# Issuing the first weight loads once the first half of x has landed

## What was changed

SyncE issues both halves of x as before, and then waits for the semaphore of the first half before it issues any piece of the weights. ScalarE's issues (the halo and the parameters) and everything else stay as they are.

```diff
@@ -284,6 +284,8 @@
             for h in range(2):
                 cols = slice(HALF * h, HALF * h + HALF)
                 sp.dma_start(x_sb[:, cols], x_own[:, cols]).then_inc(x_loaded[h], 16)
+
+            sp.wait_ge(x_loaded[0], 16)
             for n in range(N_PIECES):
                 if n == PIECE_KV:
                     sp.dma_start(kv_piece[:], w_stream[n]).then_inc(kv_loaded, 16)
```

## What the kernel has to compute

```python
h = _layer_norm(jnp.concatenate([meta, x], axis=1), ln0_g, ln0_b)
proj = x @ w_in                     # x is h here; 1024 x 7424
(a_b, a_c, a_h, a_z, q, k, v, b_z, c_u, c_z, g_logit) = jnp.split(proj, IN_SPLITS, axis=-1)
y_a = a_b * _causal_depthwise_conv(a_c * a_h, conv_w) * jax.nn.silu(a_z)
y_b = _sliding_sink_attention(q, k, v, sinks) * jax.nn.silu(b_z)
y_c = _multiscale_pool(c_u, pool_w, pool_scale) * jax.nn.silu(c_z)
gates = jax.nn.sigmoid(g_logit + b_gate).reshape(Bn, L, N_BRANCH, D_MODEL)
merged = (gates[:, :, 0] * (y_a @ w_br_a) + gates[:, :, 1] * (y_b @ w_br_b)
          + gates[:, :, 2] * (y_c @ w_br_c))
out = merged @ w_out
return _layer_norm(ALPHA * x + out, ln_g, ln_b)
```

## Where the time went without the edit

| | |
|---|---|
| time before, median of 2 | 187.96 us (186.16 to 189.76) |
| the profiled execution's own time | 188.71 us |
| its span, slowest core (core 3) | 186.9 us |
| spans of the 8 cores | 183.2 to 186.9 us |
| PE busy (matmuls) | 148.7 us, 80% |
| DVE busy (VectorE) | 141.6 us, 76% |
| POOL busy (GpSimd) | 108.2 us, 58% |
| ACT busy (ScalarE) | 88.0 us, 47% |
| DMA, read from HBM | 42.25 MB, 229 GB/s over the span |

### One profiled run, no edit

How to read it: one execution, slowest core, us unless ns; L and a number is a source line. 1 busy time by engine, 2 the same in 40 slices (tenths; PEclk the granted TensorE clock), 3 DMA queues, 4 the chain that set the end, 5 groups by cost and what they waited for, 6 DMA issues and landing times.

```text
span 186.9 us, 2080 instructions; the slowest of 8 cores (183.2 to 186.9 us)
## 1 busy us (share of the span) xinstructions
PE 148.7 (80%) x764; PEld 123.7 (66%) x764; DVE 141.6 (76%) x150; ACT 88.0 (47%) x90; POOL 108.2 (58%) x56
## 2 busy tenths in 40 slices
PE   6869999999306999999966699658999861998940
PEld 6769999997205878888744488433688641787730
DVE  0677605219999129974699999989999999879894
ACT  2062000447740395599991192391588507284000
POOL 8000750269790079939799059379699971988000
PEclk9987999999975699999999799997899996599996
DMA  6899999999911999995977286666977847000003
GB/s 154 215 310 337 324 347 324 320 337 349 337 70 39 305 282 333 338 324 219 310 282 274 100 288 237 275 226 228 293 254 289 294 139 300 14 0 4 0 0 114
DMA packets 6955, 42.92 MB, mean 230 GB/s; under 512 B 936, under 2 KB 1320, under 8 KB 1952
## 3 DMA queue, kind: packets, MB, share of 16 engines
q1 hardware_dynamic: 6560, 42.30, 67.5%
q10 hardware_dynamic: 384, 0.48, 0.9%
HBM read 42.25 MB, written 0.52 MB: 229 GB/s over the span
## 4 chain that ended last, share of the span: by engine, by line
DVE 41%; PE 27%; ACT 10%; DMA 10%; issue 9%; DVEq 0%; ACTq 0%
DVE w_lo L568 12%; PE PS L802 11%; DMA raw<-w_stream 7%; ACT w_hi L410 7%; PE PS L786 7%; DVE y_lo L573 4%; PE PS L823 3%; PE PS L906 3%; DVE xh_sb L618 3%; DMA x_sb<-x_own 3%; DVE pooledT L652 3%; DVE yT_a L592 3%; DVE probs L694 2%; DVE yT_a L594 2%; ACT probs L465 2%
## 5 line engine op out<-in xcount | busy, mean ns | idle before, releaser
L370 POOL TENSOR_TENSOR w_lo<-raw,w_hi 128x1024 fp32r<-128x1024 f32 x32 | 96.6, 3040 | 47.5 <-ACT w_hi L410 47.5
L568 DVE TENSOR_TENSOR w_lo<-raw,w_hi 128x1024 fp32r<-128x1024 f32 x32 | 59.6, 1873 | 24.7 <-ACT w_hi L410 23.8
L410 ACT ACTIVATE w_hi<-raw 128x2048 fp32r<-128x2048 f32 x32 | 60.7, 1910 | 25.1 <-DMA raw<-w_stream 14.4
L802 PE MATMUL PS<-w_hi,h_hi 128*128 128x512 f32 x88 | 39.1, 444 | 15.2 <-DVE w_lo L568 15.2
L802 PE MATMUL PS<-w_hi,h_lo 128*128 128x512 f32 x88 | 37.0, 420 | 0.0
L802 PE MATMUL PS<-w_lo,h_hi 128*128 128x512 f32 x88 | 36.7, 417 | 0.0
L802 PEld LDWEIGHTS PS<-w_hi,h_hi 128*128 128x128 f32 x88 | 18.2, 207 | 21.5 <-issue 17.8
L786 PE MATMUL PS<-hT,raw 128*128 128x130 f32 (+1 forms) x192 | 24.0, 290 | 0.0
L786 PEld LDWEIGHTS PS<-hT,raw 128*128 128x128 f32 x192 | 23.9, 202 | 0.0
L802 PEld LDWEIGHTS PS<-w_lo,h_hi 128*128 128x128 f32 x88 | 18.0, 204 | 4.4
L802 PEld LDWEIGHTS PS<-w_hi,h_lo 128*128 128x128 f32 x88 | 18.0, 205 | 4.0 <-issue 0.4
(11 more groups left out here) (146 smaller groups left out, 192.5 us busy)
## 6 DMA issues: line engine op xcount, KB each, us to landing
raw<-w_stream SPq DMA_DIRECT2D x38, 1024.0 KB, 7.9
kv_piece<-w_stream SPq DMA_DIRECT2D x1, 1024.0 KB, 12.7
x_sb<-x_own SPq DMA_DIRECT2D x2, 256.0 KB, 5.7
xh_sb<-x_halo ACTq DMA_DIRECT2D x1, 320.0 KB, 4.8
pool_wt<-pool_w SPq DMA_DIRECT2D x1, 256.0 KB, 13.3
out<-res SPq DMA_DIRECT2D x1, 256.0 KB, 2.1
out<-res ACTq DMA_DIRECT2D x1, 128.0 KB, 2.1
out<-res SPq DMA_DIRECT2D x1, 128.0 KB, 2.0
```

Of the source, the lines that this page charges most:

```text
L370: g.tensor_tensor(w_lo[:, s % SPLIT_SLOTS, part], raw[:, raw_slot(n), part], w_hi[:, s % SPLIT_SLOTS, part].bitcast(F32), ALU.subtract).th ...
L410: s.activation(w_hi[:, i % SPLIT_SLOTS, :], raw[:, raw_slot(n), :], ACT.Copy).then_inc(w_hi_ready, 1)
L568: v.tensor_tensor(w_lo[:, i % SPLIT_SLOTS, 0:LO_DVE], raw[:, raw_slot(n), 0:LO_DVE], w_hi[:, i % SPLIT_SLOTS, 0:LO_DVE].bitcast(F32), ALU. ...
L802: last = mm(PS[:, bank(group), :], a[:, k, :], w_view[w][:, k, :], start=first and k == 0 and p == 0, stop=end and k == K_PIECE - 1 and p ...
```

## Forecast, written ahead of the run

The prediction took the layer norm and weight stream chains to bound the kernel where the change acts. It summed 187.96 + 0.6 (lost stream) - 0.2 (earlier products) = 188.4 us, range 186.2 to 190.4 us.

## On the chip

Slower: a run takes 1.4% more time than it did.

The changed kernel took 190.45 us (median of 11 executions) against 188.14 us before (median of 10). The ratio is 1.014, with a 95% interval of 1.010 to 1.018. So it is 2.3 us slower, where the prediction had 188.4 us, 0.4 us above the 187.96 us it started from, and it is just outside the predicted range of 186.2 to 190.4 us.

The account below looks back on a forecast made before the run.

Parts of the forecast that it names:

- The weight stream bounds this part, and its delay goes on to the end: Early weight stream: DMA engines 98 to 99% busy past 50 us; 0.3 to 0.9 us lost goes on to the end.
- x, alone on the engines, would land at about 4.3 us: Kernel start: without weights beside them, x and halo (0.83 MB) need until about 4.3 us; first products about 1.4 us earlier.
- the sum: Whole kernel: 187.96 us plus 0.6 for the stream, minus 0.2 for earlier products, gives 188.4 us.
- The stream loses 0.1 to 0.3 MB, 0.3 to 0.9 us: Weight stream before about 5.3 us: 0.1 to 0.3 MB no longer moved, costing 0.3 to 0.9 us at 321 GB/s.
- An earlier norm would bring little: Layer norm and first products: about 1.4 us earlier, mostly off the path; only 0.2 us counted as gain.
- The way to the other side: Start of weight queue: x hardly earlier, queue 3.9 us later, nothing taken back, 191.9 us; slower by over 2%: chance 0.07.

## Review

### Why the prediction was right or wrong

The main cause of the loss is a hole in the weight stream. The change leaves nothing queued behind x while SyncE waits for it. The DMA engines fall idle when x is in, and by 24 us 0.65 MB less have arrived on the mean of the cores (5.90 against 6.55 MB), about 2.0 us of the stream, which bounds this part of the kernel. ScalarE's first rounding of a weight piece comes at 35.98 instead of 33.84 us and the time is 2.3 us longer (190.45 against 188.14 us). One core of each pair of neighbours bears most of it: the four that received next to nothing from 7 to 8 us end at 187.1 us on their mean, their neighbours at 185.4 us, and the cores of the kernel before at 184.9 us. That it is the hole is shown by letting just one piece of 1 MB out ahead of the wait: all other pieces wait for x as in the change, and the kernel took 189.5 us, 1.005 times the time before (0.999 to 1.011), on a chip where the change took 193.8 us. Making the hole 3.1 us longer made that 197.15 us, 3.3 us more. On the first chip itself the cause is read from the trace.

**The weight stream bounds this part, and its delay goes on to the end.** Right as to the mechanism, not as to its being passed on whole. Rates from 30 to 40 us are the same before and after (321 and 329 GB/s on core 3), and no byte is made up between 24 and 40 us. But of the delay of 2.1 us at the first rounding 1.1 us are left at VectorE's third difference, and the mean core ends 1.3 us later (0.75 us on the six cores at the same clock as before). The 2.3 us of the time are those of the slowest core; that they come so near to 2.0 us of stream is partly luck.

**x, alone on the engines, would land at about 4.3 us instead of 5.8, and the products start 1.4 us sooner.** Wrong, and the step that failed: it let the weights start too early in the sum and made their loss too small. x's first half was used at 6.12 us against 6.09 us before, on the mean of the cores, and the first product came 0.33 us sooner. The weights had not been what held x back on the mean of the cores. The halo, with the parameters behind it, was: in the one execution with both issued behind x's first half, that half was used at 3.68 us, against 6.05 us in the changed kernel on the same chip. And of the 1.14 MB that had come in by 7 us before the change, at most 0.87 MB were x, the halo and the parameters (so much stands there after the change on the five cores that have no weights yet), so the weights that the early issue let in were 0.27 MB or more, which the change gave up without speeding x.

**The stream loses 0.1 to 0.3 MB, 0.3 to 0.9 us.** Right mechanism, mis-sized term, as it rests on the step before: it measured 0.65 MB and 2.0 us, where the sum had 0.6 us. Two things were left out. The start was taken as 5.3 us, while SyncE issued at 6.04 us on the mean and core 0, with its issue at 6.31 us, received nothing at all from 7 to 8 us. And the stream, once begun, ran behind for another 8 us (2.37 against 2.60 MB from 12 to 20 us); why is not settled.

**An earlier norm would bring little.** Right as far as it was tried. It came only 0.36 us sooner (9.14 against 9.50 us), so the change itself says little; but with the halo behind x the norm was 4.6 us later than in the changed kernel on the same chip, and that kernel took 190.55 us in one execution, no more than the changed kernel's 193.84. Its weights were issued 2.4 us sooner, so this bounds what a norm is worth and does not price it.

**The way to the other side: x hardly earlier, the queue 3.9 us late, nothing taken back, 191.9 us.** This was nearer to what happened than the sum. x was no earlier and the queue began 4.4 us later (6.04 against 1.65 us). But only about half of that was lost, since in the kernel before, too, x and the halo had most of the transfers until about 6 us. Weight traffic given up, not the delay of the issue, is the loss.

**What a second chip adds.** There the change cost 5.1 us (188.71 to 193.84 us), at a granted clock of 0.80 instead of 0.91. The first rounding slipped by 2.9 us, VectorE's second difference by 2.3 us and its third by 4.8 us (49.9 to 54.7 us). On core 0 the later pieces kept GpSimd busy just when VectorE had six small convolution steps to do, which took 5.66 us instead of 1.98 us; on the mean of the cores they took 2.4 us more. On the first chip these steps met GpSimd already in the kernel before. Its VectorE, core 0:

```profile
48.22 1.93 DVE L592 TENSOR_SCALAR yT_a<-uT,par 128x128 f32<-128x128 f32 x1
...
50.96 2.25 DVE L592 TENSOR_SCALAR yT_a<-uT,par 128x128 f32<-128x128 f32 x1
```

The difference of 4.8 us is thus the late stream (2.3 us of it) and this meeting (2.4 us), which grew with the later pieces: one core of that execution had no meeting and ended at 182.6 us, the others at 187.5 us or later, and with one piece let out ahead of the wait the six steps took 4.1 us on the mean of the cores, between the 3.3 us of the kernel before and the 5.75 us of the changed one. What decides at either clock whether the two meet was not isolated. That small steps of VectorE grow while GpSimd works is what the Trainium skill states on the page "SBUF — State Buffer", section "SBUF: two separate sides": the two share one pair of ports, which a GpSimd instruction needs, and a VectorE instruction too if it has two inputs there (against a GpSimd instruction that reads there) or runs in a mode that uses both ports; it goes to the one that starts first, for its whole duration, and the other waits. By that rule, the trace agrees: a step of 0.29 us took 1.96 us beside a running difference of GpSimd and ended 0.08 us after it. Which of the two kinds that step is, no run shows.

### What to carry to other kernels

In a kernel bound by a stream, what counts is that something is always queued. A wait placed in front of the first transfer costs the bytes that the engines could have moved while it lasts and while the first transfer gets going; the same wait behind one megabyte cost nothing that could be measured here (a ratio of 1.005, interval 0.999 to 1.011). Before making room for an urgent load, find out which of the transfers beside it holds it back: here it was other small urgent loads, not the stream. Where the time is that of the slowest core, look at the cores one by one: a mean hides that a hole of this kind hits one core of a pair more than the other. And a delay of a stream can cost more than itself where it shifts one engine's work onto another's.

### What the runs showed of the hardware that was not expected

- x's first half (256 KB) landed no sooner without a megabyte of weights issued behind it (used at 6.12 against 6.09 us), but 2.4 us sooner without 320 KB of halo and 20 KB of parameters issued beside it by the other engine (3.68 against 6.05 us, one execution each). At 250 to 300 GB/s the halo's bytes explain 1.1 to 1.3 us of it (an estimate); the rest isn't explained. The Trainium skill says on the page "DMA: Bandwidth & Descriptors", section "Issuing engines are not separate DMA queues", that transfers started by different engines run on the same 16 DMA engines and interleave; that agrees with the 2.4 us.
- A first weight issue into empty queues brought nothing for some time on one core of each pair of neighbours: on core 0, issued at 6.31 us, 0 GB/s from 7 to 8 us and 180 GB/s from 8 to 9 us, on core 1, issued at 6.10 us, 139 and 377 GB/s. With the longer wait core 1, issued at 9.84 us, had 0 GB/s until 12 us, and core 0, issued at 8.48 us, 328 GB/s from 10 to 11 us. In both traces the core that issued later is the one that waits, in all four pairs; why is not shown.
- The kernel before took 188.14 us on a chip with a granted clock of 0.91 and 188.71 us on one of 0.80, but not because the clock costs nothing. On the mean of the cores VectorE's third difference came 4.2 us sooner on the second chip (49.9 against 54.1 us), where most cores escaped all or part of the meeting with GpSimd, and from there to the end it took 2.6 us longer (133.4 against 130.8 us). In the changed kernel's profiled execution on the first chip that last stretch took 132.5 us on the two cores at 0.80 and 130.4 us on the six at 0.91.
- VectorE's six small convolution steps took 2.06 us where GpSimd was idle and 4.1 to 8.4 us where it was at work in them, and on core 0 a step of VectorE that met a difference of GpSimd ended 0.08 us after it (49.71 after 49.63 us).
